# Eight half copies of the value cache move from the query stage to the slab stage of the expert layer

## The chip, the cores and the metric

The kernel runs on one core of one Trainium2 chip. The time is device time in microseconds (us) from the start to the end of one execution. The kernel before has a median of 2132.79 us over three runs (2131.43 to 2135.94).

## The reference

One layer of a hybrid decoder for 512 prompt tokens and 8 sample sequences of 4 tokens, model width 1024. A mixer (dilated attention beside a state-space model, one output projection) is followed by a layer norm; then comes an expert layer with product keys, and a second layer norm. The new caches are outputs too: for the samples, the key and value caches of 8 x 2048 rows are the old ones shifted by four rows, with four new rows behind.

```python
q = (tok @ w_q).reshape(n, PEER_HEADS, 2, PEER_DKEY // 2)
s1, s2 = einsum(q[:, :, 0], sub_keys[0]), einsum(q[:, :, 1], sub_keys[1])
...                                   # top 16 of each, top 16 of their sums: expert, gate
act = gelu(einsum('nd,nhkd->nhk', t, u_tab[e]))
out = einsum('nhk,nhkd->nd', g * act, v_tab[e])
...
v_all = concatenate([v_buf, v], axis=1)
new_v_sample = v_all[:, keep:]        # 8 x 2048 x 1024, of which 8 x 2044 rows are copied
```

## The kernel before, in words

Each engine has its own instruction stream, written out by hand, and semaphores order the streams. All DMAs that this change touches are issued by SyncE (SP) in program order: an instruction that waits there holds everything behind it.

**The cache copies.** `copy_half(eng, y)` (line 278) copies one of 32 pieces of the value cache from HBM to HBM, 2044 KB each, with one DMA. It needs no data of the kernel and nothing reads what it writes; only the end of the value stage waits for all 48 copies (`copied`, line 2151). Where a copy stands only decides when its bytes pass through the 16 DMA engines.

**The query stage** (about 800 to 943 us of the profile). For each of 16 blocks f of the query weights (`peer_wq`, 512 KB each): SP fetches the block into one of four buffers `uraw`, ScalarE (ACT) rounds it to its high part (`hi_of`, line 1591), GpSimd (POOL) computes the low part (`lo`, line 1598), TensorE (PE) multiplies in three products of 128x272 (lines 188 to 190) and computes the scores of the block (lines 1647, 1649), ACT copies the query out of PSUM (line 1665), and VectorE (DVE) sorts the scores. In ACT's order the rounding of block f+4 stands directly behind the copy of query f. A fetch waits until `lo` of the block four earlier has freed its buffer. Before, a half copy stands ahead of each of the fetches of blocks 4 to 15 (pieces 20 to 31), and four more (pieces 15 to 18) behind the last one, ahead of the first fetch of the expert table (`peer_u`, line 1890). The rounding of expert row 0 takes the place of "block 16" in ACT's order, behind query 12.

**The rows of the expert layer** (943 to 1236 us): 68 rows of `peer_u`, 512 KB each, go the same way through `uraw`, PE takes 24 matmuls of 128x384 for a row, and ACT applies the gelu (line 1950), while DVE finds the top experts.

**The slab stage** (1236 to 1524 us): 12 slabs of 32 tokens. For a slab PE makes eight products g of one-hot matrices (line 2040), between the halves of four rows of `peer_u`; before each product DVE builds its one-hots (lines 2080, 2084), at most two products ahead of PE. Behind one-hots 0, 2, 4 and 6 stands on DVE the low part of a row (`low`, line 2074), which needs ACT's high part of it; behind 1, 3, 5 and 7 a dot with a gathered row (line 2048), whose end lets POOL gather another 512 KB. ACT copies every product into the slab (line 1989); in between stand the gelu and the high part of the row four later. When the last product is copied, SP stores the slab (`gate`, 2048 KB, `keep_slab`, line 1913), and only behind that store come the slab's four fetches of `peer_u` and four small stores of `act`. The first of these fetches is used by `low` behind one-hots 4 of the same slab.

**The value stage** (1524 us to the end): 128 rows of `peer_v`, the same gate and act tables read back, and 160 gathers; it ends with the layer norms.

Of the kernel before, what the change touches and what calls it, by code (L numbers as in the profile page):

```python
# [148 lines left out]
def layer(nc, t):  # L149

    ctx = ExitStack()
    with ctx:
        def sem(name):
            return ctx.enter_context(nc.semaphore(name))
# [5 lines left out]
        def overlay(at, *dims, kind=F32):  # L160

            n = len(overlays)
            with nc.sbuf_tensor(f"under{n}", [P, int(at * KW)], F32):
                with nc.sbuf_tensor(f"overlay{n}", [P, int(np.prod(dims))], kind) as tensor:
                    overlays.append((tensor, dims))
            return shaped(tensor[:, :], dims)
# [111 lines left out]
        def copy_half(eng, y):  # L278

            cutout = lambda ap, lo: ap.rearrange("b s d -> b (s d)")[:, bass.ds(y * (CHUNK // 2) + lo, CHUNK // 2)]\  # L280
                .rearrange("b (s n) -> s b n", n=PIECE // 2)
            eng.dma_start(cutout(t["o_vsall"], 0), cutout(t["cache_vall"], NT * D)).then_inc(copied, 16)
# [1280 lines left out]
        QF = 2 * PH  # L1563
        qT, skT = cut(66, 2, TOK), cut(74, 2, P)

        uraw = [overlay(at, DC, P) for at in (75, 79, 159, 163)]
        us = overlay(84, 4, DC, P, kind=F32R), overlay(50, 4, DC, P, kind=F32R)
        u_in, u_hi, u_lo = [sem(f"u_in{s}") for s in range(4)], sem("u_hi"), sem("u_lo")
# [6 lines left out]
        def sp_query(sp):  # L1575
            sp.dma_start(skT, t["peer_keys"]).then_inc(skT_in, 16)
            for s in range(4):
                sp.dma_start(uraw[s], t["peer_wq"][s]).then_inc(u_in[s], 16)
            copy_half(sp, 19)
            with sp.Fori(1, QF // 4) as k:  # L1580
                for s in range(4):
                    copy_half(sp, k * 4 + (16 + s))
                    sp.wait_ge(u_lo, k * 4 + (s - 3))
                    sp.dma_start(uraw[s], t["peer_wq"][bass.ds(k * 4 + s, 1)].rearrange("f p c n -> p (f c) n")).then_inc(u_in[s], 16)
            for y in range(15, 19):
                copy_half(sp, y)

# [294 lines left out]
        def sp_up(sp):  # L1882
            for s in range(4):
                sp.sem_inc(a_stored[s], 16)
            for s in range(2):
                sp.sem_inc(slab_stored[s], 16)

            def fetch(a, s, free):
                sp.wait_ge(*free)
                sp.dma_start(uraw[s], t["peer_u"][bass.ds(a, 1)].rearrange("a p c n -> p (a c) n")).then_inc(u_in[s], 16)  # L1890

            def keep(a, s, g):

                sp.wait_ge(gelu_done, a + 5)
                sp.dma_start(t["act"][bass.ds(g, 1), :, s].rearrange("g p n -> p (g n)"), aring[:, s]).then_inc(a_stored[s], 16)

            for s in range(4):
                fetch(s, s, (u_lo, s + (QF - 3)))

            def beside(x):  # L1900
                for s in range(4):
                    fetch(x * 4 + (s + 4), s, (u_lo, x * 4 + (s + QF + 1)))
                    keep(x * 4 + (s - KEEP_LAG), (s + 1) % 4, x + (s - KEEP_LAG) // 4)

            for s in range(4):
                fetch(s + 4, s, (u_lo, s + QF + 1))
            keep(0, 0, 0)
            with sp.Fori(1, EARLY // 4) as x:
                beside(x)

            def keep_slab(n):
                sp.wait_ge(g_kept, n * GS + (GS + 4))
                sp.dma_start(t["gate"][n], slab[n % 2]).then_inc(slab_stored[n % 2], 16)

            def next_row(a):
                if a + 4 < PK:
                    fetch(a + 4, a % 4, (u_lo, QF + a + 1) if a < EARLY + LEAD else (u_lo2, a - (EARLY + LEAD) + 1))
                if a >= EARLY:
                    keep(a - KEEP_LAG, (a - KEEP_LAG) % 4, (a - KEEP_LAG) // 4)

            for n in range(SLABS):
                if n:
                    keep_slab(n - 1)
                for k in range(UPS):
                    next_row(EARLY + n * UPS + k)
            sp.wait_ge(slab_stored[0], 16 * (1 + SLABS // 2))
            for k in range(GRP):
                sp_rows(sp, 0, 0, k)
            sp.wait_ge(hot_ready, DEN // 4)
            for s in range(4):  # L1930
                sp.wait_ge(a_stored[s], 32)
            sp_gelus(sp, 0, 0)
            keep_slab(SLABS - 1)
            for a in range(TAIL, PK):
                next_row(a)
                if a == TAIL + 3:
                    sp.wait_ge(slab_stored[1], 16 * (1 + SLABS // 2))
                    sp_gates(sp, 0, 0)
            for a in range(PK - KEEP_LAG, PK):
                keep(a, a % 4, a // 4)  # L1940
# [171 lines left out]
        def sp_rows(sp, x, par, k):  # L2112

            a = x * 8 + (par * GRP + k)
            sp.wait_ge(v_lo, a + 1)
            sp.dma_start(vraw[:, k], t["peer_v"][bass.ds(a, 1)].rearrange("a p n -> p (a n)")).then_inc(vraw_in[k], 16)

        def sp_gelus(sp, x, par):
            g = x * 2 + par
            sp.wait_ge(weighted, g * GRP + 4)  # L2120
            sp.dma_start(agrp[par], t["act"][bass.ds(g, 1)].rearrange("g p k n -> p (g k) n")).then_inc(a_in[par], 16)

        def sp_gates(sp, x, par):
            g = x * 2 + par
            sp.dma_start(ggrp[par].rearrange("p (s a n) -> p s (a n)", a=GRP, n=SLAB),
                         t["gate"].rearrange("s p a n -> p s (a n)")[:, :, bass.ds(g * (GRP * SLAB), GRP * SLAB)])\
                .then_inc(gate_in[par], 16)
# [243 lines left out]
        @block.sync  # L2371
        def _(sp):
            sp_project(sp)
            sp_states(sp)
            sp_attend(sp)
            sp_ssd(sp)
            sp_out(sp)
            sp_dump5(sp)
            sp_query(sp)
            sp_up(sp)  # L2380
            sp_values(sp)
            sp_final(sp)
            sp.wait_ge(stored, stores[0])
# [68 lines left out]
```

## Time and profile before

| | |
|---|---|
| median of 3 runs | 2132.79 us |
| profiled execution | 2139.16 us, of which the span is 2137.4 us |
| PE busy | 2052.3 us, 96% of the span |
| DVE, ACT, POOL busy | 70%, 35%, 37% |
| DMA moved | 682.99 MB, mean 320 GB/s |
| o_vsall<-cache_vall from SP | 21 DMAs of 2044 KB, 30.8 us median from issue to landing |

PE's busy share says little of where time is lost, since the ends of matmuls are modelled; gaps of PE and the rows of the engines that feed it say more. In a timeline row, the bracket at the end gives how long the engine sat idle before the instruction and what ended that. In a row of stretches, PEclk is the granted TensorE clock as a share of 2.4 GHz, and "DMA share" how busy the 16 DMA engines were.

### The profile page before, as it was taken

What the parts mean: (1) busy time and instruction counts of PE and PEld (TensorE: products, weight loads), DVE (VectorE), ACT (ScalarE), POOL (GpSimd) and SP (SyncE); (2) the same over time, 40 slices, a digit from 0 to 9 for tenths busy, and PEclk for the clock granted to TensorE, in tenths of its full rate; (3) what the DMA queues carried; (4) which work ended last, traced back from release to release, by engine and by line L of the source; (5) the groups of instructions that cost most, each with busy time, mean ns of one, the idle gap of its engine ahead of it and who ended that gap; (6) DMA issues with size and microseconds to landing.
All of it is one profiled execution on the core that took longest, in us unless ns stands there. A gap on an engine that the chain in (4) does not pass through costs nothing.

```text
span 2137.4 us, 33667 instructions
## 1 busy us (share of the span) xinstructions
PE 2052.3 (96%) x12186; PEld 1711.9 (80%) x12186; DVE 1493.2 (70%) x3108; ACT 741.9 (35%) x1111; POOL 782.8 (37%) x485
## 2 busy tenths in 40 slices
PE   7999999999989999989999999999989999999998
PEld 7999985555552348889999999999978877777876
DVE  1276125555672335659879789999789898888998
ACT  2232113444440002124333355555433333333332
POOL 4334310000210004237899831122365555554530
PEclk9999998989989999999999999999999999999999
DMA  8989896875977579957999978888999999999993
GB/s 324 341 314 348 318 333 261 349 296 201 340 261 265 166 268 338 350 207 253 349 360 358 317 282 296 299 307 295 372 391 389 391 392 392 392 389 385 380 371 140
DMA packets 202347, 682.99 MB, mean 320 GB/s; under 512 B 18304, under 2 KB 84224, under 8 KB 194176
## 3 DMA queue, kind: packets, MB, share of 16 engines
q1 hardware_dynamic: 150832, 439.29, 56.9%
q0 software_dynamic: 46080, 167.79, 20.5%
q10 hardware_dynamic: 5328, 74.52, 9.7%
q8 instruction: 62, 1.02, 0.2%
q14 instruction: 45, 0.37, 0.1%
HBM read 618.78 MB, written 196.32 MB: 381 GB/s over the span
## 4 chain that ended last, share of the span: by engine, by line
PE 64%; DMA 21%; DVE 6%; issue 4%; ACT 2%; POOL 1%; SPq 0%; POOLq 0%; DVEq 0%; ACTq 0%
DMA overlay<-peer_v 17%; PE bank L188 14%; PE bank L189 13%; PE bank L190 13%; PE bank L1436 5%; PE bank L2040 4%; DMA overlay<-peer_u 3%; DVE overlay L2252 2%; PE bank L628 2%; PE bank L644 2%; PE bank L694 1%; PE bank L667 1%; ACT overlay L2160 1%; POOL overlay L1598 1%; PE bank L635 1%
## 5 line engine op out<-in xcount | busy, mean ns | idle before, releaser
L188 PE MATMUL bank<-overlay 128*128 128x384 f32 (+4 forms) x2832 | 961.4, 339 | 36.0 <-DVE overlay L2258 17.9
L189 PE MATMUL bank<-overlay 128*128 128x384 f32 (+4 forms) x2832 | 946.4, 334 | 0.0
L190 PE MATMUL bank<-overlay 128*128 128x384 f32 (+4 forms) x2832 | 945.1, 334 | 0.0
L188 PEld LDWEIGHTS bank<-overlay 128*128 128x128 f32 (+1 forms) x2832 | 534.1, 189 | 81.3 <-issue 42.5
L190 PEld LDWEIGHTS bank<-overlay 128*128 128x128 f32 (+1 forms) x2832 | 533.4, 188 | 31.5
L189 PEld LDWEIGHTS bank<-overlay 128*128 128x128 f32 (+1 forms) x2832 | 534.2, 189 | 30.3
L1877 POOL DMA_INDIRECT arena<-peer_v,arena x160 | 260.0, 1625 | 225.4 <-DVE arena L2053 207.8
L1598 POOL TENSOR_TENSOR overlay<-overlay 128x1024 fp32r<-128x1024 f32 x86 | 206.6, 2405 | 308.0 <-ACT overlay L1591 304.1
L1591 ACT CAST overlay<-overlay 128x1024 fp32r<-128x1024 f32 x144 | 150.2, 1044 | 170.8 <-DMA overlay<-peer_u 103.7
L2053 DVE SCALAR_TENSOR_TENSOR arena<-arena 128x1024 f32<-128x1024 f32 x160 | 204.7, 1279 | 0.1
L1877 POOL DMA_INDIRECT arena<-peer_rows,arena x80 | 107.8, 1348 | 244.9 <-DVE arena L2048 224.3
L2252 DVE TENSOR_TENSOR overlay<-overlay 128x1024 fp32r<-128x1024 f32 x128 | 156.1, 1220 | 44.0 <-ACT overlay L2160 43.8
L2160 ACT CAST overlay<-overlay 128x1024 fp32r<-128x1024 f32 x128 | 134.5, 1051 | 139.1 <-DMA overlay<-peer_v 137.2
L358 POOL TENSOR_TENSOR overlay<-overlay 128x1024 fp32r<-128x1024 f32 x44 | 105.1, 2396 | 174.9 <-ACT overlay L320 174.9
L1950 ACT ACTIVATE arena<-bank 128x384 f32<-128x384 f32 x128 | 63.9, 499 | 209.5 <-PE bank L190 199.7
L2164 ACT CAST overlay<-overlay 128x384 fp32r<-128x384 f32 x128 | 65.8, 514 | 199.6 <-DVE overlay L2248 199.6
L1436 PE MATMUL bank<-arena 128*128 128x512 f32 x256 | 119.6, 619 | 0.0
L1989 ACT COPY arena<-bank 128x512 f32<-128x512 f32 x96 | 103.9, 1135 | 36.4 <-PE bank L2040 36.4
L1738 DVE SCALAR_TENSOR_TENSOR arena<-arena,bank 128x1024 f32<-128x1024 f32 x80 | 96.4, 1214 | 23.1 <-DMA arena<-peer_rows,arena 21.7
L2084 DVE TENSOR_SCALAR arena<-arena 128x128 f32<-128x128 f32 x384 | 106.8, 353 | 0.0
L1436 PEld LDWEIGHTS bank<-arena 128*128 128x128 f32 x256 | 48.7, 197 | 66.0 <-issue 64.5
L2040 PE MATMUL bank<-arena 128*128 128x128 f32 x768 | 101.0, 274 | 0.0
(235 smaller groups left out, 2180.8 us busy)
## 6 DMA issues: line engine op xcount, KB each, us to landing
overlay<-peer_u SPq DMA_DIRECT2D x128, 512.0 KB
overlay<-peer_v SPq DMA_DIRECT2D x128, 512.0 KB
o_ks<-cache_k ACTq DMA_DIRECT2D x11, 4088.0 KB, 18.3
o_vsall<-cache_vall SPq DMA_DIRECT2D x21, 2044.0 KB, 30.8
arena<-cache_kT SPq DMA_DIRECT2D x32, 896.0 KB, 11.5
arena<-cache_v SPq DMA_DIRECT2D x56, 512.0 KB, 6.5
arena<-w_out SPq DMA_DIRECT2D x48, 512.0 KB, 5.6
act<-arena SPq DMA_DIRECT2D x128, 192.0 KB
```

Source lines behind the costliest of these rows:

```text
L188: pe.matmul(out, lhs[0], rhs[0], start=start, stop=False)
L189: pe.matmul(out, lhs[0], rhs[1], start=False, stop=False)
L190: return pe.matmul(out, lhs[1], rhs[0], start=False, stop=stop)
L1436: mm = pe.matmul(bank[:, 2 * (i % 2) + half, :], mixT[:, c, i * P:(i + 1) * P], w[:, half * 512:(half + 1) * 512], start=(c == 0), stop=(c ...
L1591: act.copy(us[0][:, s], uraw[s]).then_inc(u_hi, 1)
L1598: pool.tensor_tensor(us[1][:, s], uraw[s], us[0][:, s].bitcast(F32), ALU.subtract).then_inc(u_lo, 1)
L1877: pool.indirect_dma_start(gring[g % RING], None, table, bass.IndirectOffsetOnAxis(ap=at, axis=0)).then_inc(row_in[g % RING], 16)
L2040: mm = pe.matmul(bank[:, 4 + w % 4, j * P:(j + 1) * P], hot_b[:, w % 2, j], hot_a[:, w % 2, j], start=True, stop=True)
L2053: dve.scalar_tensor_tensor(acc, gring[r], w[:, bass.ds(j, 1)], acc, ALU.mult, ALU.add).then_inc(row_done, 1)
L2084: mm = dve.tensor_scalar(hot_b[:, w % 2, j], const("iota"), at(1), at(2), ALU.is_equal, ALU.mult)
L2160: act.copy(vs[0][:, j], vraw[:, k]).then_inc(v_hi, 1)
L2252: dve.tensor_tensor(vs[1][:, j], vraw[:, k], vs[0][:, j].bitcast(F32), ALU.subtract).then_inc(v_lo, 1)
```

## The change

The loop over the query blocks is written out. Copies 20 to 23 stay ahead of the fetches of blocks 4 to 7; copies 24 to 31 leave. In the slab stage, slabs 1 to 8 each get one copy, directly behind the store of the slab before and ahead of the first fetch. Copies 15 to 18 stay where they are. The number of copies and their bytes are unchanged.

```diff
             copy_half(sp, 19)
-            with sp.Fori(1, QF // 4) as k:
-                for s in range(4):
-                    copy_half(sp, k * 4 + (16 + s))
-                    sp.wait_ge(u_lo, k * 4 + (s - 3))
-                    sp.dma_start(uraw[s], t["peer_wq"][bass.ds(k * 4 + s, 1)].rearrange("f p c n -> p (f c) n")).then_inc(u_in[s], 16)
+            for f in range(4, QF):
+                if f < 8:
+                    copy_half(sp, 16 + f)
+                sp.wait_ge(u_lo, f - 3)
+                sp.dma_start(uraw[f % 4], t["peer_wq"][f]).then_inc(u_in[f % 4], 16)
             for y in range(15, 19):
                 copy_half(sp, y)
...
             for n in range(SLABS):
                 if n:
                     keep_slab(n - 1)
+                if 1 <= n <= 8:
+                    copy_half(sp, 23 + n)
                 for k in range(UPS):
                     next_row(EARLY + n * UPS + k)
```

SP's order at the end of the query stage, before: the last pass of the loop, with a copy (L282) ahead of the fetch (L1584), then the four last copies and the first fetches of expert rows (L1890).

```order
L282 DMA o_vsall<-cache_vall 16x8x4088
L1584 ISA
L1584 DMA overlay<-peer_wq 128x1024
L1580 REGISTER_ALU
L1580 COMPARE_AND_BRANCH
L282 DMA o_vsall<-cache_vall 16x8x4088 x4
L1890 DMA overlay<-peer_u 128x1024 x8
```

And after, in the same place:

```order
L1584 DMA overlay<-peer_wq 128x1024
L282 DMA o_vsall<-cache_vall 16x8x4088
L1584 DMA overlay<-peer_wq 128x1024 x9
L282 DMA o_vsall<-cache_vall 16x8x4088 x4
L1890 DMA overlay<-peer_u 128x1024 x8
```

The last nine fetches of query weights now have no copy between them; the four copies ahead of the expert rows are still there.

SP's order at the start of a slab, before: the slab store (L1913), then the fetches (L1890) and the stores of act (L1895).

```order
L1890 DMA overlay<-peer_u 128x1024
L1895 DMA act<-arena 128x384
L1913 DMA gate<-arena 128x4096
L1890 DMA overlay<-peer_u 128x1024
L1895 DMA act<-arena 128x384
```

And after, in slabs 1 to 8:

```order
L1890 DMA overlay<-peer_u 128x1024
L1895 DMA act<-arena 128x384
L1913 DMA gate<-arena 128x4096
L282 DMA o_vsall<-cache_vall 16x8x4088
L1890 DMA overlay<-peer_u 128x1024
L1895 DMA act<-arena 128x384
```

The copy stands between the store and the first fetch of the slab, in the same queue.

## Rows read from the trace of the kernel before

**Rows 1.** Stretches of all engines: busy us (instructions) of each, PEclk, DMA share, GB/s.
```profile
836.00:912.00 76.00, 71.14 (x542) 67.51 (x541) 49.56 (x260) 14.36 (x19) 21.55 (x10) 0.98 0.92 345
912.00:932.00 20.00, 11.85 (x94) 11.31 (x92) 5.00 (x26) 1.41 (x2) 0.28 (x1) 0.91 0.67 276
...
944.00:1236.00 292.00, 290.43 (x1658) 289.77 (x1659) 247.25 (x777) 115.21 (x157) 239.44 (x149) 1.00 0.89 311
1236.00:1524.00 288.00, 288.00 (x1922) 288.00 (x1921) 271.89 (x627) 165.57 (x192) 68.73 (x56) 1.00 0.83 304
...
1600.00:2100.00 500.00, 489.35 (x2126) 398.54 (x2127) 450.02 (x534) 180.33 (x241) 253.21 (x155) 1.00 1.03 384
```

**Rows 2.** Timeline of ScalarE in the query stage: start us, length us, instruction, [idle before].
```profile
820.49 0.61 ACT L1665 COPY arena<-bank 128x544 f32<-128x544 f32 x1 [1.44 <-PE bank L190]
...
835.40 0.61 ACT L1665 COPY arena<-bank 128x544 f32<-128x544 f32 x1 [1.80 <-PE bank L190]
...
849.61 1.05 ACT L1591 CAST overlay<-overlay 128x1024 fp32r<-128x1024 f32 x1 [4.71 <-DMA overlay<-peer_wq]
...
907.87 1.05 ACT L1591 CAST overlay<-overlay 128x1024 fp32r<-128x1024 f32 x1 [6.78 <-DMA overlay<-peer_wq]
...
930.59 1.04 ACT L1591 CAST overlay<-overlay 128x1024 fp32r<-128x1024 f32 x1 [19.58 <-DMA overlay<-peer_u]
...
942.80 0.61 ACT L1665 COPY arena<-bank 128x544 f32<-128x544 f32 x1 [8.25 <-PE bank L190]
```

**Rows 3.** Timeline of SyncE's DMA issues in the query stage.
```profile
821.67 0.34 SPq L1584 DMA_DIRECT2D overlay<-peer_wq  x1
...
877.89 0.34 SPq L1584 DMA_DIRECT2D overlay<-peer_wq  x1
878.45 7.04 SPq L282 DMA_DIRECT2D o_vsall<-cache_vall  x4
886.92 60.24 SPq L1890 DMA_DIRECT2D overlay<-peer_u  x8
```

**Rows 4.** Timeline of SyncE in the slab stage: the store ahead of slab 2, its first fetch, a later store.
```profile
1284.58 0.33 SPq L1913 DMA_DIRECT2D gate<-arena  x1
1284.96 0.43 SPq L1890 DMA_DIRECT2D overlay<-peer_u  x1
...
1428.58 0.33 SPq L1913 DMA_DIRECT2D gate<-arena  x1
```

**Rows 5.** Timelines of ScalarE, of VectorE and of TensorE in slab 2.
```profile
1294.85 1.05 ACT L1591 CAST overlay<-overlay 128x1024 fp32r<-128x1024 f32 x1 [6.25 <-DMA overlay<-peer_u]
...
1295.93 1.23 DVE L2074 TENSOR_TENSOR overlay<-overlay 128x1024 fp32r<-128x1024 f32 x1 [2.21 <-ACT overlay L1591]
1297.07 0.69 DVE L2080 TENSOR_TENSOR arena<-arena 128x512 f32<-128x512 f32 x1
1297.67 1.11 DVE L2084 TENSOR_SCALAR arena<-arena 128x128 f32<-128x128 f32 x4
...
1299.91 1.05 PE L2040 MATMUL bank<-arena 128*128 128x128 f32 x8
```

**Rows 6.** Waits, 1260 to 1452 us (us in total, times, longest); ScalarE's wait in slab 6.
```profile
ACT overlay L1591 <- DMA overlay<-peer_u: 44.3, 11, 6.3
...
1389.29 1.05 ACT L1591 CAST overlay<-overlay 128x1024 fp32r<-128x1024 f32 x1 [4.69 <-DMA overlay<-peer_u]
```

**Rows 7.** TensorE's first matmul behind three gaps (timeline).
```profile
901.14 1.01 PE L1647 MATMUL bank<-arena 128*128 128x128 f32 x3 [3.54 <-ACT arena L1665]
...
1578.93 0.76 PE L188 MATMUL bank<-overlay 128*128 128x512 f32 x1 [4.78 <-DVE overlay L2258]
...
1973.69 0.49 PE L188 MATMUL bank<-overlay 128*128 128x512 f32 x1 [2.59 <-DVE overlay L2258]
```

**Rows 8.** Stretches around these gaps (columns as in rows 1).
```profile
900.00:905.00 5.00, 3.86 (x17) 3.25 (x18) 3.84 (x21) 1.09 (x2) 2.36 (x1) 0.66 0.90 308
1577.00:1584.00 7.00, 5.07 (x13) 3.99 (x13) 6.84 (x12) 2.21 (x5) 5.78 (x5) 0.52 1.02 398
...
1974.00:1978.00 4.00, 4.00 (x18) 3.00 (x16) 4.00 (x6) 1.47 (x2) 2.69 (x3) 1.00 1.10 340
```

## The prediction

> **What bounds the kernel now.** I read the stretches first, to find which engine is the limit in each stage; then ScalarE's and SyncE's timelines in the query stage, where the change takes DMAs away; then those of SyncE, ScalarE, VectorE and TensorE inside one slab, where it puts them.
>
> In the query stage the DMA engines are the limit: from 836 to 912 us they are 92% busy, and from 912 to 932 us PE works only 11.85 of 20 us [rows 1]. ScalarE waits for a weight block each time [rows 2]. In the rows of the expert layer (944 to 1236 us) and in the slab stage (1236 to 1524 us) PE has no gap worth naming, at full clock: 290.43 of 292 and 288.00 of 288 us [rows 1]. The slab stage has the DMA engines 83% busy, so there seems to be room. From 1600 us on they are at 1.03 [rows 1]: the value stage is DMA-bound, and none of its bytes move. Up to the end of the slabs a microsecond gained or lost by PE goes through to the end of the kernel, since what follows is the same work, started earlier or later.
>
> **What is gained in the query stage.** Query 1 is copied out at 820.49 and query 3 at 835.40 us [rows 2]: PE's own pace is (835.40 - 820.49)/2 = 7.46 us a block. From the landing of block 8 (849.61) to that of block 15 (907.87) seven blocks take 58.26 us [rows 2], 8.32 each: a fetch and a copy. The fetch of block 8 was issued at 821.67 and that of block 15 at 877.89 [rows 3], so each lands 28 to 30 us after its issue: what stands ahead in the queue goes first. Last, four copies are issued ahead of expert row 0, whose data is used at 930.59 after an idle time of 19.58 us [rows 2]; ScalarE is held there, in order, and with it queries 13 to 15. Query 15 comes at 942.80.
>
> Afterwards nothing but fetches comes behind copy 23, and PE keeps its own pace: query 15 at 835.40 + 12 x 7.46 = 924.9 us, 17.9 us earlier. It has to be seen that the four copies that stay are hidden. The fetch of block 15 waits for the low part of block 11, which follows query 7, at 835.40 + 4 x 7.46 = 865.2; with 4 us for high and low part the copies are issued at about 869. Four copies and one fetch took 930.59 - 907.87 = 22.7 us in the full queue [rows 2]; with the fetch of block 15 (1.3 us, its share by bytes) row 0 is there at about 894. It is wanted behind query 12, at 835.40 + 9 x 7.46 = 902.5 us or a little later. So there are 8 us of cover, and if one more copy were in the way (5 to 6 us) it would still hold. SP loses no place: it issues eight DMAs fewer. The loop written out instead of a register loop changes nothing on SP that anybody waits for: its fetches are issued tens of us before their use. I take -17.9 us; bounds -10 (if ScalarE or POOL set a pace near the old one and only the stall behind query 12 goes) and -19.
>
> The rows of the expert layer follow PE; VectorE's search for the top experts starts with the last scores and moves with them. I cost this at nothing. If POOL (239.44 of 292 us busy [rows 1]) or VectorE ended these rows, the gain would be lost there in part; there is no PE gap that says so.
>
> **What is paid in the slab stage.** Stores of slabs are exactly 24.00 us apart: (1428.58 - 1284.58)/6 [rows 4]. The order inside a slab matters more than the 17% of idle DMA. In slab 2, the store is issued at 1284.58 and the first fetch 0.4 us later [rows 4]; ScalarE takes that row up at 1294.85, after waiting 6.25 us, so from 4.0 us behind the store on [rows 5]. VectorE, idle for 2.21 us, makes the low part at 1295.93, then one-hots 5 from 1297.07 to 1297.67 + 1.03 = 1298.7: 3.85 us from ScalarE's start. PE begins product 5 at 1299.91 [rows 5], 15.33 us behind the store. So PE stalls once a row lands later than 15.33 - 3.85 = 11.5 us behind the store. In slab 2 that is 10.3, in slab 6 (wait 4.69 us [rows 6]) 8.7. All waits of ScalarE for the fetches in these eight slabs are 44.3 us in 11 waits [rows 6], 5.5 a slab at most, part of it second waits; I take 5.2 and so a landing at 4.0 + 5.2 = 9.2 us.
>
> The copy goes in front of that fetch. Its price in the queue is not in any row of the slab stage. Lower bound: 22.7 us for four copies and a fetch is, by bytes (4 x 2044 + 512 KB), 5.35 us a copy. Upper bound: 8.32 us for a copy and a fetch, 80% of it by bytes, 6.65 us. I take 5.7, near the lower one, since in both cases the queue is full and the gathers that share the engines here do not grow in number while VectorE is held. The stall is then 9.2 + 5.7 - 11.5 = 3.4 us a slab; with the ends 8.7 + 5.35 - 11.5 = 2.5 and 10.3 + 6.65 - 11.5 = 5.4. VectorE cannot give it back: its work is 271.89 of 288 us [rows 1], so it needs 22.7 us a slab of its own, and it is held at the low part again in the next slab, whose store is issued that much later. Eight slabs: 8 x 3.4 = 27 us (20 to 43).
>
> The Trainium skill, "DMA: Bandwidth & Descriptors", section "Queues, rings and completion order", says that a DMA engine takes descriptors of one ring in order and goes in turn between the rings of different queues. The 28 to 30 us from issue to use [rows 3, 2] agree with the first half. By the second half gathers on POOL's queue would still be served during the copy, and the price would lie at 5.35 us plus what they take; by it alone the slabs would cost 8 x 3.05 = 24 us at my other values.
>
> **What the clock adds.** Behind PE's gap of 3.54 us the granted clock was 0.66 over 5 us, behind the one of 4.78 us 0.52 over 7 us; behind a gap of 2.59 us it stayed at 1.00 [rows 7, 8]. 0.66 over 5 us is 3.4 us at 1.2 instead of 2.4 GHz, or 1.7 us of PE work. Behind the stall PE has to finish products 5 to 7 before the next store, so this time is on the path. With 3.4 us on average, more in the first slabs and 2.9 in the later ones, I expect it in five of eight: 5 x 1.7 = 8.5 us (0 to 8 x 2.4, about 19).
>
> The Trainium skill, "TensorE: Matmul & The Clock Gate", section "HAM oscillation — how this bites in real kernels", describes a kernel whose wait for a DMA throttles the clock again at every tile. No row of the slab stage shows a gap yet. If every slab paid, the sum would be 8 x 1.7 = 13.6 us, 5 us above my value.
>
> **The sum.** -17.9 + 27 + 8.5 = +18 us on the profiled execution of 2139.2 us, so 2157; that execution lay 6.4 us above the median of the runs, which gives 2151 us. Lowest: -19 + 20 + 0 = +1, 2134 us; highest: -10 + 43 + 19 = +52, 2185 us, but not all ends meet; -17.9 + 37 + 17 = +36, 2169, is a fair upper end.
>
> **Rivals.**
> - *The idle DMA time takes the copy (not slower).* A slab has 24 x 0.17 = 4.1 us of idle DMA [rows 1]. If the fetch got past the copy, so that only throughput counted, 5.35 - 4.1 = 1.3 us would be missing a slab, 10 us in all, and the kernel would gain 18 - 10 = 8: 2125 us; with all hidden 2115. For it: ScalarE is 57% and VectorE 94% busy there, and the fetches are buffered four deep. Against it: store, copy and fetch are in one queue, the fetch is used 10 us behind its issue, and the fetches of the query stage waited behind copies. Chance 13%.
> - *The stall, but no clock loss.* All gaps stay below the size that costs clock: -18 + 22 to 27 = +4 to +9: 2137 to 2142 us. For it, 2.59 us without a drop. Chance 20%, of which 5 of no change.
> - *The gain does not get through.* POOL or the four copies left hold queries back, -10 instead of -18, or the stall is at the upper bound: 2160 to 2175. Chance 17%.
> - *Forecast*, 2144 to 2160: 50%.
>
> About 0.2%, 4 us, is what a measurement of this kernel can tell from no change. Slower by more than that: 50 + 17 + 15 = 82%; no change 5%; faster 13%. The range for 8 in 10 is 2131 to 2171 us; it leaves out most of the first rival.
>
> **What would show it.** In the profile after: query 15 at about 925 us instead of 942.80 and no idle time of PE before it; ScalarE's wait at L1591 in slabs 1 to 8 near 11 us instead of 5; a PE gap of 3 to 4 us ahead of product 5 (L2040, ended by L2084); stores 27.4 to 29 us apart in slabs 1 to 8 and 24.0 after; a granted clock below 1.00 in that stage. It is wrong if the stores stay 24 us apart, or if the value stage starts earlier than 1524 us.

## The result: the forecast direction, at three times the size

The changed kernel takes 2191.28 us (median of 8 runs, 2187.32 to 2198.18), the one before 2132.06 us (8 runs). The ratio is 1.0283, with a 95% interval of 1.0265 to 1.0301: 59 us slower. I had forecast 18 to 19 us slower and a range up to 2171 us. Here and below the ratio and its interval leave out slow runs of either kernel, so they can differ a little from the quotient of the medians. The profiled execution of the changed kernel has a span of 2198.7 us, 61.3 us more than the span before.

First the same stretches as in [rows 1], for the changed kernel; the columns are the same.

```profile
836.00:912.00 76.00, 76.00 (x595) 72.81 (x594) 49.56 (x260) 16.20 (x21) 23.94 (x10) 1.00 0.60 208
912.00:932.00 20.00, 20.00 (x149) 18.72 (x148) 14.18 (x73) 5.47 (x7) 7.17 (x3) 1.00 0.30 84
927.00:1220.00 293.00, 291.43 (x1666) 290.45 (x1665) 247.24 (x779) 115.78 (x158) 239.71 (x149) 1.00 0.89 310
...
1244.00:1512.00 268.00, 211.93 (x1281) 209.35 (x1280) 180.32 (x416) 107.32 (x129) 39.30 (x32) 0.87 0.77 274
1660.00:2160.00 500.00, 487.59 (x2122) 397.92 (x2123) 450.64 (x534) 180.87 (x243) 263.52 (x155) 1.00 1.03 384
```

The query stage has no hole any more. The rows of the expert layer and the value stage look as before. The eight slabs with a copy are where the time is: PE works 211.93 of 268 us, with a granted clock of 0.87, and the DMA engines are less busy (0.77) than in the slab stage before (0.83), although more bytes pass.

Where the time goes is read from ScalarE's copies of queries 1 and 15 (to compare with [rows 2]) and from SyncE's stores ahead of slabs 1 and 9:

```profile
822.07 0.61 ACT L1665 COPY arena<-bank 128x544 f32<-128x544 f32 x1 [1.44 <-PE bank L190]
...
926.39 0.61 ACT L1665 COPY arena<-bank 128x544 f32<-128x544 f32 x1 [5.88 <-PE bank L190]
...
1244.18 0.34 SPq L1913 DMA_DIRECT2D gate<-arena  x1
...
1512.32 0.33 SPq L1913 DMA_DIRECT2D gate<-arena  x1
```

From query 1 to query 15 it is 926.39 - 822.07 = 104.3 us; before, 942.80 - 820.49 = 122.3 [rows 2]. So the query stage gives 18.0 us. Query 1 itself came 1.6 us later in this execution, for reasons ahead of the change, so the first store is 16.4 us earlier (1244.18 against 1260.60). Eight slabs then take 1512.32 - 1244.18 = 268.1 us, 33.5 each, against 24.00: 76.1 us lost. -16.4 + 76.1 = 59.7 of the 61.3 us between the spans.

Now slab 5 of the changed kernel: SyncE, ScalarE, VectorE and TensorE, to compare with [rows 4, 5] (the same instructions stand two lines lower in the file from line 1920 on).

```profile
1377.82 0.33 SPq L1913 DMA_DIRECT2D gate<-arena  x1
1378.19 0.58 SPq L282 DMA_DIRECT2D o_vsall<-cache_vall  x1
...
1396.74 1.05 ACT L1591 CAST overlay<-overlay 128x1024 fp32r<-128x1024 f32 x1 [14.90 <-DMA overlay<-peer_u]
...
1397.81 1.23 DVE L2076 TENSOR_TENSOR overlay<-overlay 128x1024 fp32r<-128x1024 f32 x1 [10.86 <-ACT overlay L1591]
1398.95 0.69 DVE L2082 TENSOR_TENSOR arena<-arena 128x512 f32<-128x512 f32 x1
...
1400.72 1.65 PE L2042 MATMUL bank<-arena 128*128 128x128 f32 x6 [7.41 <-DVE arena L2086]
```

The chain is the forecast one, link by link: the copy behind the store, ScalarE held by the row, VectorE held by ScalarE, one-hots late, PE idle ahead of product 5. The row is taken up 1396.74 - 1377.82 = 18.9 us behind the store; 10.3 in slab 2 before. POOL's two gathers of the slab were issued while the copy was on its way:

```profile
1379.37 1.37 POOL L1877 DMA_INDIRECT arena<-peer_rows,arena  x1 [4.62 <-DVE arena L2050]
1385.37 1.37 POOL L1877 DMA_INDIRECT arena<-peer_rows,arena  x1 [4.63 <-DVE arena L2050]
```

And the waits over the eight slabs (us in total, times, longest), to compare with [rows 6]:

```profile
ACT overlay L1591 <- DMA overlay<-peer_u: 116.0, 8, 15.0
DVE overlay L2076 <- ACT overlay L1591: 83.6, 8, 10.9
...
PE bank L2042 <- DVE arena L2086: 56.1, 8, 7.5
```

ScalarE starts to wait 4.0 us behind the store, so 116.0/8 = 14.5 us of wait is a landing at 18.5 us on average, against 9.2 before. The copy delays the row by 9.3 us. With the limit of 11.5 us the gap should be 7.0, and 56.1/8 is 7.0. The period is 9.5 us longer; 2.5 us a slab are therefore not the gap. The stretches around the gap of slab 5 show them as a low clock (PE's busy time second, PEclk third from the right):

```profile
1392.00:1397.00 5.00, 1.31 (x8) 0.98 (x6) 0.00 (x0) 0.26 (x1) 0.00 (x0) 0.89 1.00 363
1397.00:1402.00 5.00, 1.28 (x6) 1.28 (x7) 4.19 (x9) 5.00 (x7) 0.00 (x0) 0.50 0.76 301
1402.00:1407.00 5.00, 5.00 (x23) 5.00 (x23) 5.00 (x12) 2.96 (x4) 1.15 (x1) 0.58 0.37 107
```

### The profile page after: what moved, and what is told of

Read it like the earlier page. It is cut to its first block, busy times and chain, and to the rows that moved or that the text cites. A ratio compares the mean times of both kernels' runs of the same rounds, so it can differ in the third digit from the quotient of the medians.

```text
span 2198.7 us, 33588 instructions
## 1 busy us (share of the span) xinstructions
PE 2067.7 (94%) x12186; PEld 1726.4 (79%) x12186; DVE 1483.5 (67%) x3108; ACT 739.3 (34%) x1111; POOL 793.4 (36%) x485
## 3 DMA queue, kind: packets, MB, share of 16 engines
q8 instruction: 62, 1.02, 0.2%
## 4 chain that ended last, share of the span: by engine, by line
PE 59%; DMA 24%; DVE 11%; ACT 3%; issue 2%; SPq 1%; POOL 0%; DVEq 0%; ACTq 0%; POOLq 0%
DMA overlay<-peer_v 14%; PE bank L188 12%; PE bank L189 12%; PE bank L190 12%; DMA overlay<-peer_u 9%; PE bank L1436 5%; DVE overlay L2254 3%; DVE arena L2055 2%; PE bank L628 2%; PE bank L644 2%; PE bank L2042 2%; PE bank L694 1%; PE bank L667 1%; ACT overlay L1591 1%; PE bank L635 1%
## 5 line engine op out<-in xcount | busy, mean ns | idle before, releaser
L1877 POOL DMA_INDIRECT arena<-peer_v,arena x160 | 270.3, 1690 | 215.4 <-DVE arena L2055 197.1
L2254 DVE TENSOR_TENSOR overlay<-overlay 128x1024 fp32r<-128x1024 f32 x128 | 156.3, 1221 | 40.8 <-ACT overlay L2162 40.8
L2042 PE MATMUL bank<-arena 128*128 128x128 f32 x768 | 109.5, 289 | 56.4 <-DVE arena L2086 56.4
L2042 PEld LDWEIGHTS bank<-arena 128*128 128x128 f32 x768 | 105.7, 203 | 59.3 <-DVE arena L2086 59.3
L2076 DVE TENSOR_TENSOR overlay<-overlay 128x1024 fp32r<-128x1024 f32 x58 | 70.9, 1222 | 104.1 <-ACT overlay L1591 104.0
```

The costliest lines, as they stand in the source:

```text
L1877: pool.indirect_dma_start(gring[g % RING], None, table, bass.IndirectOffsetOnAxis(ap=at, axis=0)).then_inc(row_in[g % RING], 16)
L2042: mm = pe.matmul(bank[:, 4 + w % 4, j * P:(j + 1) * P], hot_b[:, w % 2, j], hot_a[:, w % 2, j], start=True, stop=True)
L2254: dve.tensor_tensor(vs[1][:, j], vraw[:, k], vs[0][:, j].bitcast(F32), ALU.subtract).then_inc(v_lo, 1)
```

## The experiments

All are edits of the changed kernel. The landing is ScalarE's mean wait for the first row plus the 4.0 us from the store to where it begins.

### Copies left out

```diff
-                if 1 <= n <= 8:
-                    copy_half(sp, 23 + n)
...
-            sp.wait_ge(copied, 16 * 48)
+            sp.wait_ge(copied, 16 * 40)
```

> The changed kernel without the eight copies in the slabs; pieces 24 to 31 of the value cache are not copied at all, and the last wait is for 40 copies. It separates what the query stage gives from what the slabs take. Theory A (the gain of the query stage is whole, all the loss is in the slabs): query 15 near 925 us, the first slab store near 1243 to 1245 us (1260.60 before), stores 24.0 us apart, no gap of TensorE in the slabs, and a time of about 2115 us, 16 to 18 us under the kernel before. Rival B (part of the loss of the changed kernel comes from elsewhere, such as the value stage or the written-out loop): the time stays above 2125 us although the slabs run at 24.0 us.

2111.25 us (5 runs), ratio to the kernel before 0.9906, interval 0.9875 to 0.9937. Query 1 to query 15 took 104.3 us and the stores came 24.0 us apart, without a gap of PE in the slabs. Theory A holds: nothing but the slab copies costs time in the changed kernel, 80 us of it by the medians. The first store came at 1231.51 us, earlier than 1243 to 1245, because query 1 was 12.6 us earlier than in the changed kernel's profile (809.43 against 822.07); from query 15 to the first store it was 317.8 us in both and in the kernel before. So the gain passes through the expert rows whole, and absolute times of one profile say less than differences inside it.

### The copies behind the four fetches

```diff
             for n in range(SLABS):
                 if n:
                     keep_slab(n - 1)
-                if 1 <= n <= 8:
-                    copy_half(sp, 23 + n)
                 for k in range(UPS):
                     next_row(EARLY + n * UPS + k)
+                if 1 <= n <= 8:
+                    copy_half(sp, 23 + n)
```

> The eight copies stand in the same slabs 1 to 8, but behind the four fetches of peer_u instead of ahead of the first. The bytes per slab are the same, only the order in the queue differs. Theory A (the loss is that the copy is ahead of the first fetch in one queue): ScalarE's wait for the first fetch goes back to about 5 us, gaps of TensorE vanish or stay under 1 us, the stores are 24 to 25 us apart, and the time is 2115 to 2125 us, below the kernel before. Rival C (the eight copies cost DMA throughput: 83% busy plus 5.35 to 6.65 us in 24 is more than the engines have): stores 26 us apart or more, time over 2135 us wherever the copy stands.

2116.65 us (7 runs), ratio 0.9913, interval 0.9876 to 0.995: faster than both kernels, with all copies made. SyncE's rows of slab 3, then the stretch of the eight slabs:

```profile
1283.77 0.33 SPq L1913 DMA_DIRECT2D gate<-arena  x1
1292.37 0.59 SPq L282 DMA_DIRECT2D o_vsall<-cache_vall  x1
1307.75 0.34 SPq L1913 DMA_DIRECT2D gate<-arena  x1
...
1235.00:1428.00 193.00, 193.00 (x1287) 193.00 (x1287) 178.73 (x418) 110.32 (x129) 36.83 (x32) 1.00 1.00 381
```

The stores are 24.0 us apart and PE has no gap, with the DMA engines busy the whole time at 381 GB/s. ScalarE took the first row up 9.5 to 10.8 us behind the store, inside the limit of 11.5. The same bytes in the same slabs cost 75 us more ahead of the fetches than behind them. Behind them they cost nothing that these runs can tell from noise: 5 us by the medians against the kernel without them, with intervals that overlap. Rival C is out. So is the picture behind my first rival, that idle DMA time would take the copy wherever it stands.

### Gathers held

```diff
                     pool.wait_ge(row_done, EARLY_ROWS + g - RING + 1)
+                n, turn = divmod(g - RING, len(ROW_TURNS))
+                if 1 <= n <= 8 and turn < 2:
+                    pool.wait_ge(u_hi, QF + EARLY + n * UPS + 5)
```

> The changed kernel, with the copy ahead of the fetches as it is, but GpSimd issues the first two gathers of slabs 1 to 8 only once ScalarE has rounded the row of the first fetch. In the changed kernel that row lands 9.2 us later than before, where 5.7 were forecast. Theory G (the missing 3.5 us are two gathers of 512 KB, which were served behind the first fetch before and now share the engines with the copy and the fetch): the landing comes 3 us or more earlier, gaps of TensorE fall from about 7 to 3.5 us, stores come 28 to 30 us apart instead of 33.5, time 2145 to 2160 us. Rival H (a copy from HBM to HBM takes 9 us behind a slab store whatever else runs): gaps stay near 7 us, time 2185 to 2195 us or more.

2169.28 us (4 runs), ratio 1.02, interval 1.0156 to 1.0244. The stores came 30.4 us apart. Waits over the eight slabs:

```profile
POOL arena L1880 <- ACT overlay L1591: 161.4, 8, 22.1
ACT overlay L1591 <- DMA overlay<-peer_u: 91.9, 9, 12.5
...
PE bank L2045 <- DVE arena L2089: 31.7, 8, 5.0
```

Without 0.4 us of a second wait the landing is at 4.0 + 11.4 = 15.4 us, 3.1 earlier than in the changed kernel, and the gap 4.0 us instead of 7.0. Theory G is borne out for the landing, rival H is out. The time stayed 9 us above what I had expected, since I had the clock's share too small here again: the period is 6.4 us over 24, 2.4 us of it not gap.

### Gathers held, no copy: the control

The edits of the two runs "gathers held" and "copies left out" together; pieces 24 to 31 are not copied.

> The control for the runs with held gathers: gathers held as there, and no copy in the slabs (pieces 24 to 31 are not copied). Theory G takes 9.2 us as the landing of the first row without a copy and 15.4 with a whole one while gathers are held, so 6.2 us for a copy. If holding the gathers alone makes the landing earlier (below 9.2), the copy costs more than 6.2 us; the gathers were then already in part ahead of the fetch in the kernel before. Expected 9.0 to 9.3 us, stores 24.0 us apart, no gap, time 2107 to 2115 us. If holding gathers delays VectorE by itself, a gap ended by VectorE's dots appears and the stores come more than 24 us apart.

2111.77 us (3 runs), ratio 0.9917, interval 0.9884 to 0.9951; stores 24.0 us apart, no gap. ScalarE waited 42.9 us in eight waits, a landing at 9.4 us (9.0 to 9.3 expected). So holding the gathers brings no earlier landing when there is no copy: before the change they do not stand in the first fetch's way. With the copy they do. The copy itself takes 15.4 - 9.4 = 6.0 us.

### Half the bytes, by shorter rows

```diff
+        def copy_quarter(eng, y):
...
+            cutout = lambda ap, lo: ap.rearrange("b s d -> b (s d)")[:, bass.ds(y * (CHUNK // 2) + lo, CHUNK // 4)]\
+                .rearrange("b (s n) -> s b n", n=PIECE // 4)
...
-                    copy_half(sp, 23 + n)
+                    copy_quarter(sp, 23 + n)
```

> The changed kernel with each of the eight copies in the slabs cut to half its bytes (1022 KB; the other halves of pieces 24 to 31 are not copied). Theory G (copy 5.7 us plus about 3.5 us of gathers): the landing comes 2.9 us earlier, the gap is near 4 us, stores 29 to 30.5 us apart, time 2160 to 2170 us. Rival H (all 9.2 us are the copy's own, in proportion to its bytes): the landing comes 4.6 us earlier, the gap is 2.4 us, the clock keeps full speed, stores 26.5 us apart, time 2135 to 2140 us.

2215.03 us (2 runs), ratio 1.0394, interval 1.0353 to 1.0436: half the bytes, and 24 us slower than the whole copy. Both theories missed. PE's gaps rose to 84.3 us in eight. The copy had again 128 packets, now of 8176 bytes. By the packet records of slab 5 they took 699 ns each on average (654 ns for the 16352-byte packets in slab 5 of the changed kernel), while the 4096-byte packets of the slab's first two gathers went from 215 to 352 ns. Why packets of half the length take as long no run tells; this was not a clean halving, so the next two halve the number of packets.

### Half the bytes, by four of the eight sequences

```diff
+        def copy_batches(eng, y):
...
+            cutout = lambda ap, lo: ap.rearrange("b s d -> b (s d)")[0:NB // 2, bass.ds(y * (CHUNK // 2) + lo, CHUNK // 2)]\
+                .rearrange("b (s n) -> s b n", n=PIECE // 2)
...
-                    copy_half(sp, 23 + n)
+                    copy_batches(sp, 23 + n)
```

> The changed kernel with each slab copy cut to four of the eight sequences: half the bytes (1022 KB), and packets of 16352 bytes as in the changed kernel (the halved copy before this one had packets of 8176 bytes, took as long per packet and made the gathers slow; the kernel got slower instead of faster). The other four sequences of pieces 24 to 31 are not copied. Theory G (landing delay = copy in proportion to its bytes, 6.2 us for a whole one, plus 3.1 us for two gathers): the first fetch lands 15.3 us behind the store, gap of TensorE near 3.8 us, stores 29 to 30.5 us apart, time 2158 to 2170 us. Rival K (a copy costs a fixed time in the queue, whatever its bytes): stores stay near 33.5 us apart, time 2185 to 2195 us.

2150.71 us (8 runs), ratio 1.0088, interval 1.0051 to 1.0125. Landing 14.5 us, gap 24.0/8 = 3.0 us, stores 27.9 us apart, all a little better than theory G's numbers. A copy costs by its bytes, and rival K is out.

The same with the gathers held:

> As the run with four sequences, and in addition the first two gathers of slabs 1 to 8 are held until the first row has been rounded. Theory G: the landing is at 9.2 + 3.1 = 12.3 us, just over the limit of 11.5, the gap of TensorE is under 1.5 us, the granted clock stays at 1.00 in the slabs, stores 24.5 to 25.5 us apart, time 2120 to 2130 us. If clock losses depend on the stall, they vanish with it: the drop from the changed kernel's 33.5 to 25 us then contains 2.5 us of clock. Rival K: gap near 4 us and stores near 30.4 us apart, as with the whole copy and held gathers.

2131.5 us (8 runs), ratio 0.9979, interval 0.9939 to 1.0018. Landing 4.0 + 73.3/8 = 13.2 us (12.3 expected), gaps of 1.3 to 2.7 us in six slabs and less in two, stores 26.3 us apart (24.5 to 25.5 expected). Better than without the hold, and far from rival K, but later than the plain sum. The hold has a side effect here: the slab's fourth gather is issued only 1.9 us ahead of the next store (3.5 us at most), and its packets come in the way of the next first fetch. In slabs 1 and 4, where 29 and 19 packets of gathers ran ahead of it, the row was taken up at 11.9 and 12.0 us; in slabs 2, 3, 5, 6 and 7, with about 122 (nearly a whole gather), at 12.8 to 14.2. Slab 8 does not fit, with 38 packets and 13.2 us.

The landings in one table, in us behind the store:

| | gathers free | gathers held |
|---|---|---|
| no copy | 9.2 (kernel before) | 9.4 |
| half a copy | 14.5 | 13.2 |
| whole copy | 18.5 (changed kernel) | 15.4 |

The gathers cost nothing without a copy, 1.3 us with half of one (some 2.5 if the two undisturbed slabs with held gathers are taken) and 3.1 us with a whole one: the longer the first fetch is kept back, the more of them is served ahead of it.

The packet records of the traces show this directly. A gather is 128 packets of 4096 bytes. From the store to the last packet of the first fetch, an average of 29 gather packets ran in the kernel before, 222 with half a copy and 257, two whole gathers, with a whole one; with the whole copy and held gathers it was 12. The first packets of the slab's own gathers run 8.1 to 8.9 us behind the store, before and after (slabs 5 to 8). Before, the first fetch ended at 8.6 us on average; behind a copy it ended at 17.4.

### The copies behind the first fetch only

```diff
-                if 1 <= n <= 8:
-                    copy_half(sp, 23 + n)
                 for k in range(UPS):
                     next_row(EARLY + n * UPS + k)
+                    if k == 0 and 1 <= n <= 8:
+                        copy_half(sp, 23 + n)
```

> The eight copies of the changed kernel moved by one fetch: behind the first fetch of the slab and its act store instead of ahead of it. Theory A (what counts is that the first fetch is overtaken by nothing): the first row lands at 9 to 10 us again. The second row then lands about 19 to 20 us behind the store, with copy and gathers in front; it is used by the low part behind one-hots 6, 6 us later than the first, so its limit is about 17.5 us: a stall of 1 to 3 us is left, stores 25 to 27 us apart, time 2125 to 2145 us, between the changed kernel and the one with the copies behind all four fetches. If only the first fetch matters, stores stay 24.0 us apart and the time is 2115 to 2120 us.

2152.4 us (10 runs), ratio 1.0098, interval 1.0072 to 1.0124. The stall moved to the second row. ScalarE, then TensorE, in slab 3; the store ahead of it was issued at 1293.33:

```profile
1302.49 1.05 ACT L1591 CAST overlay<-overlay 128x1024 fp32r<-128x1024 f32 x1 [6.83 <-DMA overlay<-peer_u]
...
1313.84 1.04 ACT L1591 CAST overlay<-overlay 128x1024 fp32r<-128x1024 f32 x1 [8.04 <-DMA overlay<-peer_u]
...
1317.82 2.08 PE L2042 MATMUL bank<-arena 128*128 128x128 f32 x8 [4.68 <-DVE arena L2086]
```

The first row is there at 9.2 us, as before the change, the second at 20.5, over its limit of 17.5; stores 28.9 us apart, more than the 25 to 27 expected. And with the first two gathers held until that second row is rounded (in the edit of "gathers held", `+ 6` in place of `+ 5`):

> The copies behind the first fetch of the slab, as in an earlier run, whose stores came 28.9 us apart (25 to 27 expected) with a second row that is taken up 20.5 us behind the store, against a limit of about 17.5. Here the first two gathers of slabs 1 to 8 are held until that second row is rounded. Theory G (3.1 us of the lateness are the gathers): second row at 17 to 17.8 us, gap of TensorE under 1 us, granted clock 1.00 in the slabs, stores 24 to 25 us apart, time 2112 to 2122 us. Rival: the copy alone makes the second row late: stores stay over 27 us apart, time over 2140 us.

2130.19 us (5 runs), ratio 1.0032, interval 1.001 to 1.0054; stores 26.6 us apart (24 to 25 expected). The second row was taken up 17.5 to 19.1 us behind the store, 18.1 on average, against 20.5 without the hold. The hold takes half of the loss of time away, so at least that half is the gathers'. The rest is not cleanly the copy's: held gathers run up to the next store and come in the way there, the first rows were taken up at 9.6 to 11.4 us, and in six slabs PE now had a gap of 0.2 to 1.6 us ahead of product 5 too.

### Spread over two idle places

```diff
             for s in range(4):
                 fetch(s + 4, s, (u_lo, s + QF + 1))
+                copy_half(sp, 24 + s)
...
-                if 1 <= n <= 8:
-                    copy_half(sp, 23 + n)
                 for k in range(UPS):
                     next_row(EARLY + n * UPS + k)
+                if n in (2, 4, 6, 8):
+                    copy_half(sp, 27 + n // 2)
```

> A version meant to be best: copies 24 to 27 behind the fetches of expert rows 4 to 7, where the DMA engines are 28 to 46% busy (900 to 940 us of the kernel with the copies behind the fetches), and copies 28 to 31 behind the four fetches of slabs 2, 4, 6 and 8. All copies are made. Expected: query 15 on TensorE's own pace, stores 24.0 us apart, time within 4 us of the kernel with the copies left out (2111) and of the one with eight copies behind the fetches (2117). Rival: a copy of 5 to 6 us between fetches that are 7.5 us apart, then 4.2 us apart, holds up expert rows 8 to 10, with a gap of TensorE at 930 to 960 us and a time 3 to 10 us higher.

2111.21 us (10 runs), ratio 0.9903, interval 0.9875 to 0.9931: 20 us faster than the kernel before and level with the kernel that leaves the copies out. In the stretches of the first expert rows and of the slabs PE has no gap:

```profile
920.00:940.00 20.00, 20.00 (x116) 20.00 (x115) 19.31 (x99) 7.59 (x11) 11.43 (x5) 1.00 0.74 267
940.00:960.00 20.00, 20.00 (x116) 20.00 (x115) 19.35 (x61) 9.05 (x12) 13.46 (x7) 1.00 0.60 190
1228.00:1420.00 192.00, 192.00 (x1282) 192.00 (x1281) 177.78 (x416) 109.28 (x129) 36.77 (x32) 1.00 0.91 338
```

The rival, a hold-up of expert rows 8 to 10, did not occur. The eight copies behind the fetches gave 2116.65; the intervals of the two overlap, so which is better is open.

## Why the prediction was wrong in size

**The query stage: right.** Forecast -17.9 us, measured -18.0 from query 1 to query 15, in every variant. The step that rested on PE's own pace of 7.46 us held, and the four copies left there were hidden as worked out: ScalarE has no wait for row 0. The gain also passed through to the slabs, 317.8 us from query 15 to the first store in both. The rival of a lost gain is out.

**The mechanism in the slabs: right.** Copy ahead of the fetch in one queue, row late, product 5 late; a limit of 11.5 us behind the store. Measured landing 18.5 minus 11.5 gives the measured gap of 7.0 us. With the copy behind the fetches instead, the gaps were gone.

**The failed step: the price of the copy in the queue.** I took 5.7 us, between 5.35 and 6.65, "since ... the gathers that share the engines here do not grow in number while VectorE is held". The copy alone was within those bounds, 6.0 us. But the delay of the row was 9.3 us. The number of gathers did not grow; what grew was the part of them that is served before the row. Their place relative to the fetch was assumed fixed, and it is not: two gathers that used to run behind the first fetch now run beside the copy and the fetch, 257 packets ahead of the fetch's end instead of 29. That term was missing from the sum and from both bounds, and it is worth 3.1 us a slab. Both of my bounds came from the query stage, where POOL gathers nothing. The prediction's sentence on the Trainium skill, "DMA: Bandwidth & Descriptors", section "Queues, rings and completion order" (an engine goes in turn between the rings of different queues), named this: the price is 5.35 us plus what the gathers take. I then priced what they take at nothing. The runs with held gathers agree with that section.

Forecast gap 3.4 us, measured 7.0: over eight slabs 56 us instead of 27.

**The second mis-sized term: the clock.** Forecast 8.5 us, five slabs of 1.7; measured 8 x 2.5 = 20 us. It followed from the first: all gaps were 6.5 to 7.5 us, and the clock was low in all eight slabs. The Trainium skill, "TensorE: Matmul & The Clock Gate", section "HAM oscillation — how this bites in real kernels", describes a throttle at every tile of a kernel that waits for DMA, and here each slab with the whole copy paid. With gaps of 4.0 us (gathers held) it was 2.4 us a slab, with 3.0 us (four sequences) 0.9, with no gap nothing. Not quite all of it is the clock: slabs of the four-sequence kernels with a gap and a granted clock of 1.00 also lose 0.3 us beside the gap. Nor does it go by the length of the gap. In the changed kernel slabs 1 and 8 (gaps of 6.9 and 6.6 us) lost 1.7 us beside it, slab 2 (7.0 us) 2.3 and slabs 3 to 7 (6.5 to 7.5 us) 2.8 to 3.0. So the price was too small in six of eight slabs, and the count of five too low.

**The sum again.** -16.4 + 56 + 20 = +60, measured +61.3 between the spans. Neither my "fair upper end" of +36 nor the highest sum of +52 reaches it, because the missing term was in no bound.

**The rival on the other side** was wrong about the place and right about the room: the engines do have time for eight copies in these slabs, at 1.00 busy and without a gap of PE, if nothing that is awaited stands behind them.

## What to carry to other kernels

Bulk traffic without a deadline goes behind the last fetch of a burst, never between a store that releases a burst and its first fetch; the busy share of the DMA engines does not say which it is. A delay of one transfer is priced as what stands ahead of it in its own queue plus whatever other queues have in flight during the longer wait, so a bound taken from a stage without those other queues is no bound. And a stall of several microseconds on TensorE is priced with the clock behind it: here a third more on top of a 7 us gap.

## What the runs showed of the hardware

- Eight slabs ran with the DMA engines at 1.00 and 381 GB/s without a gap of PE, while 0.77 at 274 GB/s went with 56 us of gaps.
- Halving a copy by shorter rows (packets of 8176 bytes) made it no shorter and slowed the gathers' packets beside it from 215 to 352 ns; halving it by half the packets made it shorter. The cause is open.
- The clock does not follow the length of a gap alone. In the kernel with four sequences and held gathers, a gap of 2.74 us left it at 1.00 and one of 2.21 us was followed by 0.57 over 4 us. With four sequences and free gathers, two gaps of 3.0 us left it at 1.00 over the slab, and one of 2.76 us did not (0.94). For the first pair, PE's first matmul behind the gap and the stretch from there:

```profile
1381.86 0.82 PE L2051 MATMUL bank<-arena 128*128 128x128 f32 x5 [2.74 <-DVE arena L2095]
...
1382.00:1386.00 4.00, 4.00 (x29) 4.00 (x30) 4.00 (x9) 4.00 (x6) 1.89 (x2) 1.00 0.69 215
```

```profile
1408.36 1.01 PE L2051 MATMUL bank<-arena 128*128 128x128 f32 x3 [2.21 <-DVE arena L2095]
...
1408.00:1412.00 4.00, 3.64 (x15) 3.65 (x16) 4.00 (x10) 4.00 (x6) 1.87 (x2) 0.57 0.91 293
```
